# A fused decoder layer: v rows of the expert table gathered by slot instead of by token, and summed on TensorE alone

## What was changed

- v rows are gathered in another order. One gather takes 32 slots of 4 tokens (128 rows of 4 KB as before) instead of one slot of 128 tokens; the index list for it is a transposed copy made once per tile.
- v gathers run 8 half-steps behind the u gathers of the same tile. GpSimd's loop is u of half-step h+1, then v of half-step h-8; the loop is 9 turns longer.
- The dot products of 8 half-steps (32 slots) are collected; gelu, gate and a 32x32-block transpose are done once for the eight. ScalarE spreads the weights into a zeroed buffer, so that each gather has a 128x32 weight matrix in which a column is a token.
- TensorE multiplies the 4 gathers of a half-step with 128x32 weights, each on its own group of 32 columns of the array, into its own 32 partitions of the same bank, 8 products of 512 columns for a half-step. VectorE adds no rows. ALPHA times x enters the sum as a product with a scaled, permuted identity, so that ScalarE copies the finished sum out of PSUM for the prompt tiles and y is written in pieces of 8 rows.
- The lists that place the pieces between the half-steps are unchanged.

```diff
-        def rows_on_vector(h):
-
-            if h in H0:
-                return 1
-            for until, rows in ((28, 1), (69, 2), (109, 3), (N_HALL, 2)):
-                if h < until:
-                    return rows
-
-        ND = [rows_on_vector(h) for h in range(N_HALL)]
-        VSUM = [sum(ND[:h]) for h in range(N_HALL + 1)]
-        FSUM = [4 * h - VSUM[h] for h in range(N_HALL + 1)]
+        LAG_V = 8
+        N_STEP = N_HALL + LAG_V + 1
+        N_Q = N_HALL // 8
+        Y_AT = [H0[t + 1] + LAG_V + 1 for t in range(PT)]
...
-            for t in range(TILES):
+            for t in range(PT):
                 sp.wait_ge(s_fin, t + 1)
-                sp.dma_start(o["y"][t * P:t * P + ROWS[t], :], x_sb[0:ROWS[t], t, :]).then_inc(s_out, 16)
+                for k in range(4):
+                    for b in range(4):
+                        row, at = t * P + 32 * b + 8 * k, 32 * k + 8 * b
+                        sp.dma_start(o["y"][row:row + 8, :], x_sb[at:at + 8, t, :]).then_inc(s_out, 16)
+            sp.wait_ge(s_fin, TILES)
+            for k in range(4):
+                sp.dma_start(o["y"][SEQ + 8 * k:SEQ + 8 * k + 8, :], x_sb[40 * k:40 * k + 8, PT, :]).then_inc(s_out, 16)
...
-            def load_v(h):
-                t, s0 = half_slots(h)
-                for r in range(4):
-                    if h >= 2:
-                        if r < ND[h - 2]:
-                            pool.wait_ge(s_vf, VSUM[h - 2] + r + 1)
-                        else:
-                            pool.wait_ge(s_free, FSUM[h - 2] + r - ND[h - 2] + 1)
-                    nc.gpsimd.indirect_dma_start(uv[buf(h, r)][:, D:2 * D], None, half_rows,
-                                                 bass.IndirectOffsetOnAxis(eidx_u[:, t, s0 + r:s0 + r + 1], 0),
-                                                 element_offset=D).then_inc(s_vr[buf(h, r)], 16)
-
+            def load_v(g):
+
+                t = half_slots(g)[0]
+                if g >= 2:
+                    pool.wait_ge(s_free, g - 1)
+                for k in range(4):
+                    c = 32 * ((g - H0[t]) // 8) + 8 * k + g % 8
+                    nc.gpsimd.indirect_dma_start(uv[buf(g, k)][:, D:2 * D], None, half_rows,
+                                                 bass.IndirectOffsetOnAxis(vidx_u[:, t % 3, c:c + 1], 0),
+                                                 element_offset=D).then_inc(s_vr[buf(g, k)], 16)
...
             load_u(0)
-            for h in range(N_HALL):
+            for h in range(N_STEP - 1):
                 if h == 0:
                     pool.wait_ge(s_sf, 8)
                 if h + 1 < N_HALL:
                     if h + 1 in H0:
                         pool.wait_ge(s_idx, H0.index(h + 1) + 1)
                     load_u(h + 1)
-                load_v(h)
+                if h >= LAG_V:
+                    load_v(h - LAG_V)
...
-            def first_row(h, r):
-
-                t = half_slots(h)[0]
-                return all(ND[k] == 4 for k in range(H0[t], h)) and r == ND[h]
-
-            def half_rows(h):
-                t, s0 = half_slots(h)
-                M = ROWS[t]
-                for r in range(ND[h], 4):
-                    b = buf(h, r)
-                    pe_eng.wait_ge(s_dg, FSUM[h] + r - ND[h] + 1)
-                    pe_eng.wait_ge(s_vr[b], 16 * (h // 2 + 1))
+            def add_half(g):
+
+                t, n, j = half_slots(g)[0], g // 8, g % 8
+                pe_eng.wait_ge(s_sw8, n + 1)
+                if g in H0[:PT]:
                     for c2 in range(2):
-                        last = mm(PB[c2][0:M, :], diag[b][:, 0:M], uv[b][:, D + c2 * 512:D + c2 * 512 + 512],
-                                  first_row(h, r), False)
-                    last.then_inc(s_free, 1)
-                if h + 1 in H0 or h + 1 == N_HALL:
-                    pe_eng.wait_ge(s_vf, VSUM[h + 1])
-                    for c2 in range(2):
-                        last = mm(PB[c2][0:M, :], (ident if t < PT else C("ident4"))[:, 0:M],
-                                  acc_v[:, c2 * 512:c2 * 512 + 512], False, True)
-                    last.then_inc(s_y, 1)
+                        mm(PB[c2][:, :], alpha_p, x_sb[:, t, c2 * 512:c2 * 512 + 512], True, False)
+                for k in range(4):
+                    pe_eng.wait_ge(s_vr[buf(g, k)], 16 * (g // 2 + 1))
+                for c2 in range(2):
+                    for k in range(4):
+                        c = 32 * (8 * k + j)
+                        last = mm(PB[c2][q32[k], :], spread_w[n % 2][:, c:c + 32],
+                                  uv[buf(g, k)][:, D + c2 * 512:D + c2 * 512 + 512],
+                                  g == H0[PT], g + 1 in H0 or g + 1 == N_HALL)
+                last.then_inc(s_free, 1)
 
             pe_eng.wait_ge(s_qe, 8)
             todo = pieces()
-            for h in range(N_HALL):
+            for h in range(N_STEP):
                 for _ in range(pieces_at(h)):
                     next(todo)
-                if h in H0[1:]:
-                    pe_eng.wait_ge(s_lv, NORMS.index(("out", H0.index(h) - 1)) + 1)
-                half_rows(h)
+                if h in Y_AT:
+                    pe_eng.wait_ge(s_yc, Y_AT.index(h) + 1)
+                if h > LAG_V:
+                    add_half(h - LAG_V - 1)
...
-            def half_diagonals(h):
-                M = ROWS[half_slots(h)[0]]
-                idm = ident if h < N_HP else C("ident4")
-                act.wait_ge(s_w8, h + 1)
-                if h >= 2:
-                    act.wait_ge(s_free, FSUM[h - 1])
-                for r in range(ND[h], 4):
-                    b = buf(h, r)
-                    sc.activation(diag[b][:, 0:M], idm, ACT.Copy, scale=w8[:, b:b + 1]).then_inc(s_dg, 1)
-
+            def spread_weights(n):
+
+                if n < 2 or n == N_Q - 1:
+                    act.wait_ge(s_sz, 2 if n < 2 else 3)
+                act.wait_ge(s_w8, n + 1)
+                if n >= 2:
+                    act.wait_ge(s_free, 8 * (n - 1))
+                if n < N_Q - 1:
+                    for b in range(4):
+                        r = slice(32 * b, 32 * b + 32)
+                        dst = spread_w[n % 2][r, :].rearrange("p (k c) -> p k c", k=4)[:, :, 8 * b:8 * b + 232:33]
+                        last = sc.activation(dst, w_slot[r, n % 2, :].rearrange("p (k j) -> p k j", k=4), ACT.Copy)
+                else:
+                    last = sc.activation(spread_w[n % 2][:, 0:1024:33], w_slot[:, n % 2, :], ACT.Copy)
+                last.then_inc(s_sw8, 1)
+
+            id4 = ident.rearrange("p (b k j) -> p k b j", b=4, k=4)
+            sc.activation(alpha_p.rearrange("p (k b j) -> p k b j", k=4, b=4), id4, ACT.Copy, scale=ALPHA)
...
-                link(ve.tensor_scalar(eidx_u[:, t, 0:ns], fa[:, 0, 0:ns], 2.0, None, ALU.mult))
+                ve.tensor_scalar(eidx_u[:, t % 2, 0:ns], fa[:, 0, 0:ns], 2.0, None, ALU.mult)
+                link(ve.transpose(ff[:, 0, 0:ns], fa[:, 0, 0:ns]))
+                if t >= 3:
+                    dve.wait_ge(s_free, H0[t - 2])
+                link(ve.tensor_scalar(vidx_u[:, t % 3, 0:ns], ff[:, 0, 0:ns], 2.0, None, ALU.mult))
...
             def dot_rows(h):
 
                 t = half_slots(h)[0]
+                n = h // 8
                 for r in range(4):
-                    b = buf(h, r)
+                    b, c = buf(h, r), 4 * (h % 8) + r
                     dve.wait_ge(s_ur[b], 16 * (h // 2 + 1))
                     last = ve.tensor_tensor_reduce(out=uv[b][:, 0:D], in0=uv[b][:, 0:D], in1=x_sb[:, t, :],
                                                    scale=1.0, scalar=0.0, op0=ALU.mult, op1=ALU.add,
-                                                   accum_out=dots[:, b:b + 1])
+                                                   accum_out=dots[:, n % 2, c:c + 1])
                 last.then_inc(s_dot, 1)
 
-            def weigh_rows(h):
-
-                t, s0 = half_slots(h)
-                h4 = slice(buf(h, 0), buf(h, 0) + 4)
-                dve.wait_ge(s_gl, h + 1)
-                ve.tensor_tensor(w8[:, h4], gel[:, h4], gw[:, t, s0:s0 + 4], ALU.mult).then_inc(s_w8, 1)
+            def weigh_rows(n):
+
+                t, s0 = half_slots(8 * n)
+                dve.wait_ge(s_gl, n + 1)
+                link(ve.tensor_tensor(dots[:, n % 2, :], dots[:, n % 2, :], gw[:, t % 2, s0:s0 + 32], ALU.mult))
+                if n >= 2:
+                    dve.wait_ge(s_sw8, n - 1)
+                ve.transpose(w_slot[:, n % 2, :], dots[:, n % 2, :]).then_inc(s_w8, 1)
                 settle(s_w8)
-                for r in range(ND[h]):
-                    b = buf(h, r)
-                    dve.wait_ge(s_vr[b], 16 * (h // 2 + 1))
-                    if h in H0 and r == 0:
-                        last = ve.tensor_scalar(acc_v, uv[b][:, D:2 * D], w8[:, b:b + 1], None, ALU.mult)
-                    else:
```

(157 more changed lines are left out.)

## The program it belongs to

```python
def block_tail(x, mix, w_out, ln_g, ln_b, w_pq, sub_keys, u_tab, v_tab):
    h = layer_norm(ALPHA * x + mix @ w_out, ln_g[0], ln_b[0])
    return layer_norm(ALPHA * h + peer_ffn(h, w_pq, sub_keys, u_tab, v_tab), ln_g[1], ln_b[1])

    def one(xb):                      # in peer_ffn, for a block of tokens
        ...
        g = jax.nn.softmax(fs, axis=-1)
        u = u_tab[eidx]
        v = v_tab[eidx]
        a = jax.nn.gelu(jnp.einsum('pd,phkd->phk', xb, u).astype(jnp.float32), approximate=False)
        return jnp.einsum('phk,phkd->pd', (g * a).astype(v.dtype), v)
```

## Baseline

| | value |
|---|---|
| median time of 3 runs | 2173.1 us |
| span of the profiled execution | 2165.5 us |
| PE / DVE / ACT / POOL busy | 1668.6 / 1590.8 / 477.9 / 1258.5 us |
| moved by DMA, mean rate | 698.12 MB, 322 GB/s |
| software DMA queue (the gathers are most of it) | 604.58 MB |
| L792, issue of u gathers (x544) | 616.9 us busy, 1134 ns each |
| L804, issue of v gathers (x544) | 602.1 us busy, 1107 ns each |
| L1657, diagonals of weights on ACT (x265) | 90.9 us busy |
| chain that ended last | POOL 33%, PE 22%, DVE 19%, DMA 12%, issue 11% |

### Profiler output for the unedited kernel

The page is one execution under the profiler, slowest core; times in us unless marked ns, Lnnn a source line. Parts: engine busy times, 40 slices in busy tenths (PEclk is TensorE's granted clock), DMA queues, the critical chain, the costliest instruction groups (busy, mean ns, idle before and its releaser), DMA issues.

```text
span 2165.5 us, 19961 instructions
## 1 busy us (share of the span) xinstructions
PE 1668.6 (77%) x6372; PEld 990.3 (46%) x6372; DVE 1590.8 (73%) x3271; ACT 477.9 (22%) x1102; POOL 1258.5 (58%) x1129
## 2 busy tenths in 40 slices
PE   7999988994879864958787979698686774594545
PEld 6544656691434432336555656576434242131211
DVE  3532772297888985876799999978697887569775
ACT  1221333122524510211111121121161340111010
POOL 0000000006777787677678877877777777467775
PEclk9999967996989977979989999899898896797777
DMA  4211773237999999999999999999999999999997
GB/s 143 79 74 67 50 273 117 101 118 280 377 408 369 369 333 404 378 403 395 404 410 369 357 395 409 349 410 410 408 403 409 409 407 415 408 380 409 352 373 271
DMA packets 203512, 698.12 MB, mean 322 GB/s; under 512 B 37712, under 2 KB 51728, under 8 KB 194896
## 3 DMA queue, kind: packets, MB, share of 16 engines
q0 software_dynamic: 161504, 604.58, 72.1%
q1 hardware_dynamic: 41904, 92.27, 13.0%
HBM read 690.38 MB, written 10.55 MB: 324 GB/s over the span
## 4 chain that ended last, share of the span: by engine, by line
POOL 33%; PE 22%; DVE 19%; DMA 12%; issue 11%; SPq 1%; ACT 1%; DVEq 0%; POOLq 0%; ACTq 0%
POOL arena L792 17%; POOL arena L804 15%; PE bank L826 13%; DMA arena<-in_uv,arena 11%; PE bank L2152 8%; DVE arena L2053 4%; DVE arena L2071 2%; DVE arena L1793 2%; DVE arena L1790 2%; POOL arena L771 1%; PE bank L838 1%; DVE arena L1795 1%; DMA arena<-in_kwin 1%; SPq L2127 1%; DVE arena L1845 1%
## 5 line engine op out<-in xcount | busy, mean ns | idle before, releaser
L826 PE MATMUL bank<-arena 128*128 128x254 f32 (+15 forms) x4570 | 1306.3, 447 | 429.3 <-DMA arena<-in_uv,arena 289.1
L826 PEld LDWEIGHTS bank<-arena 128*128 128x128 f32 (+5 forms) x4570 | 745.3, 192 | 952.1 <-issue 663.8
L792 POOL DMA_INDIRECT arena<-in_uv,arena x544 | 616.9, 1134 | 371.5 <-DVE arena L1861 174.0
L2053 DVE CUSTOM_DVE_ANT_0 arena<-arena 128x1024 f32<-128x1024 f32 x544 | 649.2, 1225 | 237.8 <-DMA arena<-in_uv,arena 230.4
L804 POOL DMA_INDIRECT arena<-in_uv,arena x544 | 602.1, 1107 | 187.7 <-issue 155.8
L2071 DVE SCALAR_TENSOR_TENSOR arena<-arena 128x1024 f32<-128x1024 f32 x274 | 352.0, 1285 | 34.6 <-DMA arena<-in_uv,arena 25.1
L1657 ACT ACTIVATE arena<-arena 128x128 f32<-128x128 f32 (+1 forms) x265 | 90.9, 388 | 845.3 <-DVE arena L2063 845.1
L2152 PE MATMUL bank<-arena 128*128 128x272 f32 (+7 forms) x960 | 254.5, 454 | 19.0 <-DMA arena<-in_xT 8.0
L2152 PEld LDWEIGHTS bank<-arena 128*128 128x128 f32 (+2 forms) x960 | 151.1, 185 | 118.7 <-issue 86.2
L757 POOL DMA_DIRECT2D arena<-out_p_kc x2 | 1.4, 687 | 317.9 <-DMA out_s_C<-arena 317.9
L1361 ACT ACTIVATE arena<-bank 128x512 f32<-128x512 f32 (+6 forms) x230 | 110.7, 518 | 199.4 <-PE bank L838 162.5
(11 more groups left out here) (245 smaller groups left out, 756.9 us busy)
## 6 DMA issues: line engine op xcount, KB each, us to landing
arena<-in_w_pq SPq DMA_DIRECT2D x10, 2048.0 KB, 10.5
arena<-in_uv,arena POOLq DMA_INDIRECT x1088, 8.3
arena<-in_w_out SPq DMA_DIRECT2D x6, 2048.0 KB, 11.6
arena<-in_w_in SPq DMA_DIRECT2D x5, 2048.0 KB, 7.3
arena<-in_w SPq DMA_DIRECT2D x4, 2048.0 KB, 12.2
arena<-in_w_pq SPq DMA_DIRECT2D x8, 1024.0 KB, 18.4
arena<-in_subk SPq DMA_DIRECT2D x3, 1024.0 KB, 9.1
arena<-in_xT SPq DMA_DIRECT2D x2, 1088.0 KB, 7.8
```

The costliest lines, as they stand in the source:

```text
L792: nc.gpsimd.indirect_dma_start(uv[buf(h, r)][:, 0:D], None, half_rows, bass.IndirectOffsetOnAxis(eidx_u[:, t, s0 + r:s0 + r + 1], 0))\
L826: return te.matmul(out, l, r, start=start, stop=stop)
L2053: last = ve.tensor_tensor_reduce(out=uv[b][:, 0:D], in0=uv[b][:, 0:D], in1=x_sb[:, t, :], scale=1.0, scalar=0.0, op0=ALU.mult, op1=ALU.add ...
```

## On the chip

Slower: a run takes 0.72% more time than it did.

The changed kernel took 2188.7 us, the median of 16 runs (2178.63 to 2198.38), against 2173.39 us of 16 runs of the kernel before on the same chips: ratio 1.0072, 95% interval 1.0052 to 1.0092. It is slower by 0.7%. The profiled execution has a span of 2187.2 us; the busy times went down on every engine (PE 1511.0, DVE 1228.7, ACT 348.8, POOL 1180.3 us), the bytes stayed at 698.18 MB.

A forecast was written before the change was run, and what follows sets the result against it. The prediction took the gathers on DMA to bound the kernel from 540 us on. Filling holes saves 60 us, the u-only start costs some 27, net about 33: 2140 us, range 2095 to 2190.

The forecast's parts named there:

- What bounds the kernel: From 540 us on, gathers fill DMA (1.00 to 1.02 in first and middle stretches); the change cannot lower that floor.
- The holes to be filled: The 1625 us stretch, about 629 MB at 387 GB/s on average, takes 1565 us at 402 GB/s, 60 less.
- The u-only start: First eight half-steps gather u alone: DMA needs about 5 us each, VectorE about 8.5, so some 27 us go unused.
- TensorE's cost: TensorE's v products in a half-step with three rows on TensorE: 5.4 us before, 2.6 us after.
- The way to the other side: Whole kernel: transfers set the rate, which stays, and the u-only start costs 27 us: 2200 us; slower by over 1%: 0.18.
- The rival, v buffers held by TensorE's pieces: Experiments' rival: the middle loses as v buffers wait for TensorE; without delay still 2180 to 2195 us; no chance given.

## Looking back

### Why the prediction was wrong

**The outcome and its cause.** The kernel became 0.7% slower (2188.7 against 2173.39 us) because v rows are gathered 8 half-steps behind u rows. With nothing but the delay taken out (each group of 32 slots multiplied with the weights of the group before, so all transfers and instructions stay) it took 2150.24 us, ratio 0.9892. So the delay costs about 1.8%, 38 us by the medians. The rest of the change, new row order, four column groups, no additions on VectorE, and v products that need not wait for weights of their own half-step, is together worth about 1.1%. The delay itself moves no byte; it makes a stretch at each end in which only one of the two streams runs, and in neither could the kernel keep DMA full. DMA time lost in a stretch can be counted as its length times the share by which its rate lies under the 393 GB/s of the middle. With the delay it is (393-281)/393 x 68 = 19 us at the start and (393-268)/393 x 84 = 27 us at the end; without the delay it is 1 us and 15 us. That difference of 30 us is the difference of the two traces (1681 and 1650 us from the first dot product on); the traced execution without the delay was the slowest of its four, so the medians show 38.

**What bounds the kernel: right.** The prediction held that the gathers fill DMA and the change can't lower that floor. In the middle, 127 half-steps, TensorE's busy time fell from 1143 to 978 us and VectorE's from 1249 to 896 us, while the rate went from 391 to 393 GB/s at a share of 1.00 in both. VectorE's idle time before its dot products rose from 238 to 597 us.

**The holes to be filled: the main step that failed.** The prediction took the whole phase, with a mean rate of 387 GB/s, to 402 GB/s by filling holes, and drew 60 us from it. Counted as above, the kernel before had lost only 29 us against 393 GB/s: 6 in the first eight half-steps, 8 in the middle, and 15 behind the last dot products, where little is left to load. In the middle DMA was taken for 1.00 of the time at 391 GB/s already, so waits were not what kept the rate under 402, and with far less work on two engines it came to 393. The changed kernel gained 20 us in the middle, and 12 of these are no gain of rate: 605.7 MB passed there before (1549 us x 391 GB/s) and 600.9 after (1529 x 393), since the delay had moved bytes to the tail, and 4.8 MB are 12 us. That leaves 8 us, a single pair of traces, where 60 had been forecast. Even with the delay taken out the change was worth 23 us (1.1%). The 52 us by which this term fell short are more than the whole miss of 49 us against the forecast of 2140.

**The u-only start: right in mechanism, too dear by 8 us.** The prediction gave VectorE, with its pieces and four dot products, 8.5 us for a half-step where DMA needs 5, and 27 us lost. Eight half-steps took 68 us, 8.5 each, with VectorE busy for 63.5 of them. With the retrieval pieces taken out of these half-steps they took 58 us. But other transfers ran in the stretch too: 19.1 MB passed in it, where eight half-steps of u are 16.8, so the DMA time lost was 19 us and not 27, and the start before the change had lost 6 already. TensorE's clock stood at 0.50, its 1.2 GHz level, throughout this stretch (0.84 before the change). TensorE was busy for 44 of the 68 us, and VectorE was the one that set the pace.

**The drain at the end: missing, the second step that failed.** The prediction charged the delay once, at the start. But what a delay leaves undone at the start has to be done at the end: the stretch behind the last dot products grew from 28 to 84 us. Most of this growth is no loss: 22.5 MB passed in it instead of 5.1, which is 44 us at the rate of the middle and was taken from the other two stretches. The other 12 us are DMA time lost (27 instead of 15). They come from the ring, which holds two half-steps: a buffer is gathered again only when its product is done, and so GpSimd issued eight gathers and then waited 4.1 to 5.3 us for TensorE, again and again. With a ring of four half-steps for these last rows the stretch took 73 us and the kernel 2182.03 us (ratio 1.004).

**The sum redone.** In DMA time lost, the change adds 14 us at the start (6 to 19.4), 12 at the end, and takes 8 off in the middle: 17 us slower from the first dot product on, where the medians of the timed runs stand 15 us apart. The prediction had 27, nothing and 60.

**TensorE's cost: right, and of little weight.** The prediction had 2.6 us for the v products of a half-step. The 16 instructions took 1.92 us where the granted clock was 1.00 (2.4 GHz) and 3.3 to 3.6 us where it was 0.50 to 0.57 (near the 1.2 GHz level). At full clock that is 0.12 us for an instruction; at full width 16 instructions of 512 columns took 7.05 us at a clock of 1.00, 0.44 us each. The Trainium skill, page TensorEngine Tiling (Array Packing), section Theoretical Speedup, gives up to 4 times for a dimension of at most 32; this trace agrees with 0.44/0.12 = 3.7. TensorE sat idle for 410 us until gathered rows landed (289 us before), so much of what it was freed of turned into waiting.

**The way to the other side: nearly what happened, and partly by luck.** The prediction's strongest rival was that the rate stays as it is and the u-only start is paid in full, 2200 us, 11 above the result. The rate did stay. But the 27 us that it charged to the start are close to what both ends together cost (14 + 12), of which the prediction knew only one. The outcome, 0.7% slower, lies in the class within 1%, which had been given 28%; the 2200 us belonged to the class given 18%.

**The rival, v buffers held by TensorE's pieces.** GpSimd's waits for TensorE before v gathers did grow from 30 to 124 us, the longest 16.3 us. But without the delay they were 117 us in a kernel 1.8% faster, and with the products laid before the pieces they were 111 us and the kernel took 2180.18 us (ratio 1.0038). So the order of TensorE's work is worth some 8 us of the middle. Most of the waiting seems to be covered by transfers under way: during the longest wait, from 1531 to 1548 us, the DMA share was still 0.90. What that wait consists of was not taken further.

### What to carry to other kernels

A delay between two streams on a saturated resource is paid at both ends: ask what the resource does while only the first runs and while only the last one drains, and size each by the engine or the ring of buffers that paces it there. Count time as lost only where bytes could have moved; a stretch that grows because work was moved into it has not cost its whole length. Before crediting a change with filling a transfer queue, add up stretch by stretch what there is to gain, and look at the share and the rate together: at a share of 1.00, 391 GB/s went to 393 and no further although the two engines behind it lost 14% and 28% of their work. A variant that keeps all instructions and uses stale data can price a delay that the right data would need.

### What else the runs showed of the hardware

TensorE, busy for 44 of the first 68 us in short bursts between waits for ScalarE, was granted 0.50 of its clock the whole time, where 62 busy us of 87 had been granted 0.84 before the change. In the drain with the deeper ring, the same 16 instructions came at either level from one half-step to the next: 1.92 us at a granted clock of 1.00 and 3.62 us at 0.54, in turn. And gathers of v alone ran at 5.0 to 5.2 us for 2.1 MB there, close to GpSimd's own pace of 4 x 1.24 us for four issues; so at the end, issue and transfer bind almost together.
